# Building a dense gate matrix once with 128-wide one-hot rows, keeping half of it in memory, and summing gathered rows in two accumulators

### What is the reference?

```python
experts = jnp.take_along_axis(cand_i.reshape(T, PEER_HEADS, 256), top_j, axis=-1)   # numbers 0..16383
gates = jax.nn.softmax(top_s, axis=-1)

def block(args):                       # 128 tokens, 128 = 8 heads x 16 chosen experts
    xb, eb, gb = args
    u = jnp.take(expert_down, eb, axis=0)
    a = jax.nn.gelu(jnp.einsum('tkd,td->tk', u, xb), approximate=False)
    w = jnp.take(expert_up, eb, axis=0)
    return jnp.einsum('tk,tkd->td', gb * a, w)
```

### Which lines change?

The gate matrix is built whole, ahead of the loop. A batch is 4 tokens instead of 8, and both keys' rows are now 128 wide and made by VectorE, with one operation per token and row kind: the comparison with the key, and for the first key also the multiplication with the gate part, are one instruction with per-partition scalars. ScalarE copies half of each product to the matrix in SBUF and half to a staging tile that is written to DRAM; during the loop the third and fourth quarters are read back once the first and the second have been used. In the gathered part, even and odd rows are summed in two accumulators that are added at the end of a block.

```diff
-BATCH = 8
-SHARE = 5
+BATCH = 4
 BATCHES = DT // BATCH
+SPOOL_T = 2 * BATCH
+SPOOLS = DT // SPOOL_T
...
+    gates_dram = nc.dram_tensor("gates_kept", (2, P, DT, QT), F32, kind="Internal").ap()
...
-        gate_mat = W[:, 6144:6144 + DT * 2 * QT].rearrange("p (t i) -> p t i", t=DT)
+        gate_mat = W[:, 6144:6144 + DT * 2 * QT].rearrange("p (h t i) -> p h t i", h=2, i=QT)
...
# SyncE: tile loads, and the read-back after quarters 0 and 1
+            for q in range(QUARTERS):
+                with sp.Fori(q * QT // TRING, (q + 1) * QT // TRING, 1) as i:
+                    for r in range(TRING):
+                        tile_loads(i * TRING + r, r)
+                if q < 2:
+                    if q == 0:
+                        for side in range(2):
+                            sp.wait_ge(gate_spooled[side], 16 * (SPOOLS // 2))
+                    sp.wait_ge(weights_ready, (q + 1) * QT)
+                    sp.dma_start(gate_mat[:, q].rearrange("p t i -> p (t i)"),
+                                 gates_dram[q].rearrange("p t i -> p (t i)")).then_inc(gate_back[q], 16)
...
# ScalarE
-            def second_key_rows(n, side, tokens):
...
-                for t in range(tokens):
-                    last = nc.scalar.activation(far[:, t * P:(t + 1) * P], iota[:], ACT.Square,
-                                                bias=key_now[:, side, t:t + 1], scale=-1.0)
...
-                nc.scalar.activation(hot_j[:, side, 0:tokens].rearrange("p t j -> p (t j)"), far[:, 0:tokens * P],
-                                     ACT.Relu, bias=one, scale=-1.0).then_inc(hot_j_ready, 1)
...
+                rows_ = tr[:, side].rearrange("p (t q i) -> p q t i", t=BATCH, q=QUARTERS)
+                nc.scalar.activation(gate_mat[:, :, bass.ds(t0, BATCH), :], rows_[:, 0:2], ACT.Copy)
+                return rows_[:, 2:4]
...
+            def spool(m, side):
+
+                act.wait_ge(gate_stored, 2 + 2 * (m + 1))
+                act.dma_start(gates_dram[:, :, bass.ds(m * SPOOL_T, SPOOL_T), :].rearrange("q p t i -> p q (t i)"),
+                              gate_stage[:, side].rearrange("p q t i -> p q (t i)")
+                              ).then_inc(gate_spooled[side], 16)
...
             def experts(q, i, more):
...
-                    gate_step(q, i, 2 * part)
...
# VectorE
-            def first_key_rows(n, side, quarter, t0, share):
...
+            def hot_rows(n, side, t0):
...
                 dve.wait_ge(gate_full, n + 1)
...
+                V.tensor_copy(key_now[:, side], picked[:, :, bass.ds(t0, BATCH)])
+                dve.drain()
+                for t in range(BATCH):
+                    now = [key_now[:, side, a, t:t + 1] for a in range(5)]
+                    V.tensor_scalar(hot_j[:, side, t], iota_h, now[1], None, ALU.is_equal)
+                    for part in range(3):
+                        V.tensor_scalar(hot_i[:, side, part, t], iota_h, now[0], now[2 + part],
+                                        ALU.is_equal, ALU.mult)
+                dve.drain().then_inc(hot_ready, 1)
...
-                    dve.wait_ge(up_free, unit * TOPK + (part + 1) * RING + r)
-                    V.scalar_tensor_tensor(acc[:, 0], up_ring[:, r], coef[:, part, r:r + 1], acc[:, 0],
+                    dve.wait_ge(up_free, unit * TOPK + (part + 1) * RING + r - 1)
+                    total = acc_odd if r % 2 else acc[:, 0]
+                    V.scalar_tensor_tensor(total, up_ring[:, r], coef[:, part, r:r + 1], total,
                                            ALU.mult, ALU.add).then_inc(up_free, 1)
...
             def experts(q, i, more):
...
-                    gate_step(q, i, 2 * part)
                     tile_weights(q, i, 2 * part)
                     dot_products(unit, q // 2, part)
-                    gate_step(q, i, 2 * part + 1)
...
# TensorE: one product per token and part, now 128 columns, only ahead of the loop
-                        last = T.matmul(tr[:, side, t * QT:(t + 1) * QT], hot_j[:, side, t], hot_i[:, side, part, t],
+                        last = T.matmul(tr[:, side, t * P:(t + 1) * P], hot_j[:, side, t], hot_i[:, side, part, t],
...
-                    if q < QUARTERS - 1:
-                        gate_products(i * TILES_UNIT + (t + (q + 1) * BATCHES), t % 2)
                     tile_sums(unit, t)
```

More of the change, by code:

```diff
@@ L54 @@
 GT2_PIECES = 4
-BATCH = 8
-SHARE = 5
+BATCH = 4
 BATCHES = DT // BATCH
-assert BATCHES == QUNITS * TILES_UNIT
+SPOOL_T = 2 * BATCH
+SPOOLS = DT // SPOOL_T
 TRING = 4
@@ L224, in hybrid_block @@
         hot_j = at_keys(BATCH * P).bitcast(BF16).rearrange("p (r t j) -> p r t j", r=2, t=BATCH)
[L225 to L231, removed]
-        x1_dense = W[:, 2816:2816 + DENSE_B * D].rearrange("p (b n) -> p b n", b=DENSE_B)
-        gate_mat = W[:, 6144:6144 + DT * 2 * QT].rearrange("p (t i) -> p t i", t=DT)
+        hot_i = at_keys(3 * BATCH * P).bitcast(BF16).rearrange("p (r a t i) -> p r a t i", r=2, a=3, t=BATCH)
+        picked = at_keys(5 * DT).rearrange("p (a t) -> p a t", a=5)
+        x1_dense = W[:, 2816:2816 + DENSE_B * D].rearrange("p (b n) -> p b n", b=DENSE_B)
+        acc_odd = W[:, 2816 + DENSE_B * D:2816 + (DENSE_B + 1) * D]
+        gate_rest = cand
+        gate_half = key_s2[:, 0].bitcast(BF16)
+        iota_h = key_s[:, 0].bitcast(BF16)[:, 0:P]
+        gate_mat = W[:, 6144:6144 + DT * 2 * QT].rearrange("p (h t i) -> p h t i", h=2, i=QT)
         wring = sb("wring", [P, WRING, KD, P])
@@ L292, in hybrid_block @@
         zeros = weights[:, TRING - 1, 0:P]
+        key_now = take(2 * 5 * BATCH).rearrange("p (r a t) -> p r a t", r=2, a=5)
+        gate_stage = dot_junk.rearrange("p r n -> p (r n)").bitcast(F32).rearrange(
+            "p (r q t i) -> p r q t i", r=2, q=2, i=QT)
         c_rows2 = weights.rearrange("p r t -> p (r t)").rearrange("p (k n) -> p k n", k=KD)
@@ L397, in hybrid_block @@
         chosen_ready = sem("chosen_ready")
-        key_now_ready = sem("key_now_ready")
         zeros_ready = sem("zeros_ready")
-        far_ready = sem("far_ready")
-        hot_i_ready = sem("hot_i_ready")
-        hot_j_ready = sem("hot_j_ready")
+        hot_ready = sem("hot_ready")
         gate_full = sem("gate_full")
         gate_stored = sem("gate_stored")
+        gate_spooled = [sem(f"gate_spooled{r}") for r in range(2)]
+        gate_back = [sem(f"gate_back{r}") for r in range(2)]
         act_full = sem("act_full")
@@ L520, in _, with tile_loads @@
             sp.wait_ge(h2T_used, 1)
[L521 to L530, removed]
+            def tile_loads(n, r):
+                sp.wait_ge(act_full, n + 1)
+                sp.dma_start(tile_down[r], down_tiles[bass.ds(n, 1)].rearrange("o p k n -> (o p) k n")
+                             ).then_inc(tile_down_in[r], 16)
+                sp.wait_ge(tile_done, n + 1)
+                sp.dma_start(tile_up[r], up[bass.ds(n * P, P), :]).then_inc(tile_up_in[r], 16)
+            for q in range(QUARTERS):
[9 more added lines that the diff above has]
+                                 gates_dram[q].rearrange("p t i -> p (t i)")).then_inc(gate_back[q], 16)
             for b in range(DENSE_B):
@@ L745, in _, with store_gates, spool_gates @@
                     act.sem_inc(mixer_act, 1)
-            def second_key_rows(n, side, tokens):
-                act.wait_ge(key_now_ready, n + 1)
-                act.wait_ge(hot_j_ready, n + 1)
-                for t in range(tokens):
-                    last = nc.scalar.activation(far[:, t * P:(t + 1) * P], iota[:], ACT.Square,
-                                                bias=key_now[:, side, t:t + 1], scale=-1.0)
-                last.then_inc(far_ready, 1)
-                act.wait_ge(far_ready, n + 1)
-                nc.scalar.activation(hot_j[:, side, 0:tokens].rearrange("p t j -> p (t j)"), far[:, 0:tokens * P],
-                                     ACT.Relu, bias=one, scale=-1.0).then_inc(hot_j_ready, 1)
-            def store_gates(n, side, quarter, t0):
-                act.wait_ge(gate_full, n + 3)
[L764 to L767, removed]
+            def store_gates(n, side, t0):
+                act.wait_ge(gate_full, n + 3)
+                rows_ = tr[:, side].rearrange("p (t q i) -> p q t i", t=BATCH, q=QUARTERS)
[6 more added lines that the diff above has]
+                              ).then_inc(gate_spooled[side], 16)
+            def spool_gates(m, side):
+                for j in range(2):
+                    rows_ = store_gates(m * 2 + j, j, m * SPOOL_T + j * BATCH)
+                    nc.scalar.activation(gate_stage[:, side, :, j * BATCH:(j + 1) * BATCH, :], rows_,
+                                         ACT.Copy).then_inc(gate_stored, 1)
             def tile_activations(unit, t):
@@ L773, in tile_activations @@
                 nc.scalar.activation(weights[:, t % TRING], mm[:, t % 2, 0:DT], ACT.Gelu).then_inc(tile_gelu, 1)
[L775 to L785, removed]
             def experts(q, i, more):
@@ L795, in experts @@
```

(52 more changed lines are left out.)

### What did one profiled run look like?

One profiled execution on the slowest core, in us unless ns is written; L12 is line 12 of the kernel. 1 busy time (PEld: TensorE's weight loads), 2 busy tenths in 40 slices (PEclk: granted clock), 3 DMA queues, 4 the chain that ended last, 5 costly groups with the idle time before them and its releaser, 6 DMA issues.

```text
span 1829.3 us, 28046 instructions
## 1 busy us (share of the span) xinstructions
PE 1493.4 (82%) x8406; PEld 1019.4 (56%) x8406; DVE 1314.5 (72%) x2818; ACT 667.9 (37%) x1721; POOL 638.1 (35%) x553
## 2 busy tenths in 40 slices
PE   6898877678983598988888888897988888889884
PEld 6567444556873465555555555555655555555552
DVE  1123332576887778988888898898888987877876
ACT  0112222222118945455444544545444544011011
POOL 0000000000002034554555546455464454655562
PEclk9997889798995699999999999998999999999998
DMA  8832002111442258988989889898898988999995
GB/s 304 336 107 72 1 12 92 58 57 60 138 146 97 92 211 301 388 318 333 357 306 367 330 300 380 301 377 318 298 390 311 360 342 292 411 358 362 410 365 226
DMA packets 131990, 470.28 MB, mean 257 GB/s; under 512 B 14545, under 2 KB 16337, under 8 KB 131793
## 3 DMA queue, kind: packets, MB, share of 16 engines
q0 software_dynamic: 73728, 268.47, 38.5%
q1 hardware_dynamic: 57184, 197.27, 29.2%
q10 hardware_dynamic: 1008, 3.67, 0.5%
HBM read 465.16 MB, written 4.19 MB: 257 GB/s over the span
## 4 chain that ended last, share of the span: by engine, by line
DVE 36%; PE 20%; issue 14%; DMA 14%; DVEq 8%; ACT 4%; POOL 3%; SPq 1%; ACTq 0%; POOLq 0%
DVE x_sb L1222 10%; DMA work<-in_down,staged 8%; DVE work L1209 7%; PE mm L1339 6%; DVE W L1189 5%; PE mm L1357 4%; DVEq L1188 4%; PE mm L1397 4%; PE mm L1444 4%; DMA work<-in_up,staged 3%; ACT W L754 2%; DVE W L1184 2%; DMA wring<-in_w_ada 1%; POOL work L570 1%; DMA x_sb<-in_x 1%
## 5 line engine op out<-in xcount | busy, mean ns | idle before, releaser
L1493 PE MATMUL mm<-h2T,wring 128*128 128x256 f32 x2048 | 465.4, 381 | 13.0 <-ACT work L773 13.0
L1493 PEld LDWEIGHTS mm<-h2T,wring 128*128 128x128 f32 x2048 | 390.1, 191 | 122.3 <-issue 74.7
L570 POOL DMA_INDIRECT work<-in_down,staged x256 | 300.5, 1174 | 239.4 <-DVE work L1209 159.2
L570 POOL DMA_INDIRECT work<-in_up,staged x256 | 302.0, 1180 | 218.6 <-DVE x_sb L1222 152.0
L754 ACT ACTIVATE W<-iota,W 128x128 bf16<-128x128 f32 x928 | 284.0, 387 | 256.9 <-DVE W L1183 256.8
L1222 DVE SCALAR_TENSOR_TENSOR x_sb<-work,x_sb 128x1024 f32<-128x1024 f32 x256 | 328.8, 1284 | 33.3 <-DMA work<-in_up,staged 7.6
L1209 DVE CUSTOM_DVE_ANT_0 work<-work,x_sb 128x1024 bf16<-128x1024 f32 x256 | 302.6, 1222 | 67.4 <-DMA work<-in_down,staged 66.1
L1485 PE MATMUL tr<-W 128*128 128x32 bf16 x3072 | 98.7, 179 | 148.4 <-ACT W L758 140.6
L1485 PEld LDWEIGHTS tr<-W 128*128 128x128 bf16 x3072 | 90.4, 98 | 178.4 <-ACT W L758 162.7
L1504 PE MATMUL sc<-wring,work 128*128 128x512 f32 x256 | 147.6, 706 | 26.4 <-DVE work L1228 25.5
L1504 PE MATMUL sc<-h2T,work 128*128 128x512 f32 x256 | 130.0, 632 | 26.7 <-DVE work L1228 26.6
(11 more groups left out here) (211 smaller groups left out, 1688.1 us busy)
## 6 DMA issues: line engine op xcount, KB each, us to landing
wring<-in_down_tiles SPq DMA_DIRECT2D x128, 512.0 KB, 8.5
wring<-in_up SPq DMA_DIRECT2D x64, 512.0 KB, 6.8
h2T<-in_up SPq DMA_DIRECT2D x64, 512.0 KB, 4.9
wring<-in_w_ada SPq DMA_DIRECT2D x48, 512.0 KB, 4.5
wring<-in_w_query SPq DMA_DIRECT2D x32, 512.0 KB, 3.3
W<-in_w_in SPq DMA_DIRECT2D x3, 2048.0 KB, 17.7
W<-in_w_out SPq DMA_DIRECT2D x1, 4096.0 KB, 12.7
work<-in_down,staged POOLq DMA_INDIRECT x256, 8.9
```

The source lines that it names most:

```text
L570: nc.gpsimd.indirect_dma_start(ring[:, r % RING], None, table, bass.IndirectOffsetOnAxis(ap=staged[:, side, r:r + 1], axis=0),).then_inc(a ...
L1493: last = T.matmul(mm[:, bank, 0:DT], tile_down[slot][:, k], h2T[:, 0, k], start=(k == 0), stop=(k == KD - 1))
```

### What were the times without the change?

| | us |
|---|---|
| median of 3 runs | 1831.22 (1829.61 to 1832.15) |
| span of the profiled execution | 1829.3 |
| TensorE (PE) busy | 1493.4 (82%) |
| VectorE (DVE) busy | 1314.5 (72%) |
| ScalarE (ACT) busy | 667.9 (37%) |
| GpSimd (POOL) busy | 638.1 (35%) |

### Did it help?

Change in run time: +4.2%.

The changed kernel takes 1907.19 us in the median of 4 runs (1905.71 to 1911.63), against 1830.41 us for the kernel before: a ratio of 1.042, with a 95% interval of 1.0405 to 1.0441. It is slower by 77 us.

The account below looks back on a forecast made before the run. The prediction took VectorE's unhidden build and a transfer-bound loop as the limits: 1831 + 162 for the build - 50 for the loop = 1943 us, lowered to 1930 for likely overlap of scalar reads, range 1850 to 1985.

Parts of the forecast that it names:

- What bounds each stage: Expert loop: bound by transfers once no gates are built in it; build ahead of it: VectorE's short operations, with nothing hiding them.
- The build, said to cost 162 us more: Build ahead of the loop: 64 batches of 3.9 us on VectorE, 250 us against 88 before.
- the 0.11 us taken off for bf16: VectorE's rows in the build: 0.11 us less per bf16 row, from a cast at 0.29 against an ordinary operation at 0.42.
- The 13 us taken off for an overlap of scalar reads: Build: some overlap of the scalar reads was called likely, so 1930 us was said instead of the sum of 1943.
- Gate work out of the loop, said to gain 95 us: Twelve earlier units of the loop: 302 MB at 377 instead of 331 GB/s, 95 us taken of 111.
- Reading half of the matrix back, said to cost 46 us: Loop: 22 us of transfers for 8.4 MB, plus twice 12 us of tile loads queued behind a read.
- the 24 us for tile loads that queue behind the reads: Loop: twice the tile loads queue behind a 4.2 MB read, an estimated 12 us each.
- Two accumulators, said to be hidden by transfers: Gathered part of the loop: two accumulators shorten VectorE's chain, but transfers hide this, so no gain was counted.
- the sum without overlap: Whole kernel: 1831 + 162 - 50 = 1943 us, before allowing for overlapping scalar reads.
- The case in which rows follow each other every 0.09 us: Build: batch 1.9 us, build 122, 34 more; with read-backs hidden and 95 us gained, 1770 us. Chance of faster: 0.12.

### Why was the prediction right in its direction, and which steps missed?

The main cause of the slower kernel is the build ahead of the loop. VectorE now makes 1,024 one-hot rows there with one instruction each, and nothing runs beside it that the end waits for: it takes 258 us where it took 88. The loop behind it became 94 us shorter, which is not enough to pay for that. With constants in place of the per-partition scalars (which leaves the gate matrix without its meaning, but keeps the number and shapes of the operations) the build fell by 98 us and the kernel by 99, to 1808 us, which is 1.2% below the kernel before. So the same stage, with the same number of instructions, would not have made the kernel slower without the price of those scalars.

- **What bounds each stage.** The prediction had the loop bound by transfers once no gates are built in it, and the build by VectorE. Both hold: the mean DMA share from 830 to 1880 us is 0.98, at 384 GB/s, and no batch waits for another engine.
- **The build, said to cost 162 us more.** It cost 170. The rates came from operations of another stage that had one and two per-partition scalars. They were said to come to 0.17 us for a comparison and 0.23 for a product row, and 0.17 and 0.22 to 0.23 were measured; a batch took 3.97 us instead of 3.9. The price of a scalar was right. The rest of the rate was partly luck: the time of four such operations runs from the first start to the last end, so that they start 0.32 and 0.26 us apart and not 0.34 and 0.28, and the 0.11 us taken off for bf16 came from two other operations, a cast and a subtraction of 256 elements. The measured rows are 0.09 us below 0.32 and 0.26, so the two errors cancelled. Those operations also read from PSUM instead of SBUF, so how much of the 0.09 is due to bf16 is open. Without scalars the rows started 0.10 us apart. The Trainium skill, "Vector Engine (DVE) Microarchitecture Reference", section 5.2, in the paragraph on rate slope and fixed cost, puts a built-in operation at about 1.04 ns a column plus about 75 ns. The Trainium skill, "VectorE: DVE Perf Modes", in its perf-mode tier table, gives a bf16 `tensor_scalar` in SBUF the 4x mode. An estimate from both pages is 33 + 75 = 108 ns for 128 elements, and the run with constants agrees at 0.10 us; the changed kernel, with scalars, stands at 0.17 and 0.22 for the same shapes.
- **The 13 us taken off for an overlap of scalar reads.** This step failed. No overlap was seen: a row took 0.06 us more for each scalar than with constants, the second scalar as much as the first.
- **Gate work out of the loop, said to gain 95 us.** With one accumulator and no read-backs, where nothing else in the loop was changed, the kernel took 1901 us with a build 171 us longer: the loop gained 100.
- **Reading half of the matrix back, said to cost 46 us.** This term was mis-sized: without the reads the kernel took 18 us less. The failed part is the 24 us for tile loads that queue behind the reads. TensorE did stand for 24 us at the first read and for 25 at the second; at the first, 8.6 of them passed before the read was even issued, as it and the next tile loads waited for the last tile of the quarter. The transfers lost about 3 us in that gap (an estimate: 8.7 us at a DMA share of 0.65 and 235 GB/s instead of 388), and hardly any while the loads queued (a share of 0.94 over those 15 us, and of 1.01 from 1080 to 1130 us). In a stage bound by transfers an engine's wait costs what the transfers lose. The 8.4 MB themselves are 22 us at 388 GB/s, and the 18 measured leave no room for a charge on top.
- **Two accumulators, said to be hidden by transfers.** This step failed in part. With one accumulator put back the kernel took 11 us more, of the 31 that VectorE spends on it (0.49 us in each of 64 groups of four sums). The DMA share in the last full stretch of the loop is 0.99 with two and 0.98 with one, 391 and 388 GB/s. The likely path is that a gather can start only when the sum has left its buffer: GpSimd's gathers waited 102 us for sums with two accumulators and 112 with one. It was not tried by itself.

The total came nearer than its terms, and that is luck: the forecast was 1930 us, 23 above the result. The loop's gain was 44 us larger than said (28 in the read-backs, 11 in the accumulators, 5 in the gate work) and the build 8 us longer, so the sum without overlap was 36 too high; the 13 us for an overlap that does not exist brought it nearer. The case in which rows follow each other every 0.09 us, given as the strongest way to a faster kernel, came nearly true in the run with constants (0.10 us). The kernel then took 1808 us, less than before but not the 1770 said for this case: the build took 160 us and not 122, 12 of them in waits for TensorE.

### What carries over to other kernels?

Work that is moved out of a loop into a stage of its own costs all of its time there: here the loop gained 100 us from having no gates to build, and the build ahead of it, in wider rows and with scalars, took 170 us more. Before many short VectorE instructions are written, count them and price each by a row with the same operands, scalars included: bf16 rows of 128 elements started 0.10, 0.17 or 0.22 us apart with none, one or two per-partition scalars. In a loop bound by transfers, price a stall by the DMA share while it lasts, not by the engine that waits; and a wait that stands in a queue ahead of other loads stops these too.

### What did the runs show of the hardware?

- A per-partition scalar adds 0.06 us between the starts of consecutive VectorE operations, the second about as much as the first, also for bf16 rows.
- Gathers and tile loads together moved 384 GB/s on average from 830 to 1880 us, and up to 409 in single slices of 47.7 us; without the reads of the gate matrix slices reached 410 too.
- During the build TensorE was granted 0.53 of its clock from 554 to 750 us, near its lower level of 1.2 GHz, while it was busy 77 of 196 us and waited for VectorE between batches; the twelve products of a batch took 1.46 us of 3.97, and VectorE never waited for them, so this cost nothing here:

```profile
554.00:750.00 196.00, 77.15 (x646) 65.63 (x647) 174.26 (x826) 31.61 (x96) 4.14 (x5) 0.53 0.14 47
...
561.75 1.46 PE L1475 MATMUL tr<-W 128*128 128x128 bf16 x12 [2.53 <-DVEq L1187]
```
